# Attention values of sixteen heads in groups of four, the last four in pairs

## The diff under test

`values` takes a first head and a count of heads (two, unless told). In the loop, the turns h = 4, 8 and 12 run the values of heads h - 4 to h - 1 as one group behind one wait for the copies of all four; the turns 2, 6 and 10 run none; turn 14 runs those of heads 12 and 13 and the end those of 14 and 15, as before.

```diff
-                def values(h):
-                    pe.wait_ge(p_copied, h0 + h + 2)
-                    if h >= 8 and h % 4 == 0:
-                        pe.wait_ge(in_ready, PAIR0[stage_name] + h // 4 - 1)
-                    c = (h % 4) // 2
-                    pair = []
...
-                    for o, w, v in pair:
-                        T.matmul(o, v[0], w[:, 0:S], start=True, stop=False)
-                    for o, w, v in pair:
-                        T.matmul(o[:, P:S], v[1], w[:, S:SEG], start=False, stop=True).then_inc(pv_done, 1)
+                def values(first, count=2):
+                    pe.wait_ge(p_copied, h0 + first + count)
+                    if first >= 8 and first % 4 == 0:
+                        pe.wait_ge(in_ready, PAIR0[stage_name] + first // 4 - 1)
+                    for h in range(first, first + count, 2):
+                        c = (h % 4) // 2
+                        pair = []
...
+                        for o, w, v in pair:
+                            T.matmul(o, v[0], w[:, 0:S], start=True, stop=False)
+                        for o, w, v in pair:
+                            T.matmul(o[:, P:S], v[1], w[:, S:SEG], start=False, stop=True).then_inc(pv_done, 1)
...
-                    if h and h % 2 == 0:
+                    if h and h % 4 == 0:
+                        values(h - 4, 4)
+                    elif h == H - 2:
                         values(h - 2)
                 values(H - 2)
```

More of the change, by code:

```diff
@@ L2391, in weights_T @@
                     ins.then_inc(p_tr, 1)
-                def values(h):
-                    pe.wait_ge(p_copied, h0 + h + 2)
-                    if h >= 8 and h % 4 == 0:
-                        pe.wait_ge(in_ready, PAIR0[stage_name] + h // 4 - 1)
-                    c = (h % 4) // 2
-                    pair = []
-                    for odd in range(2):
-                        o = ps[DH * odd:DH * odd + DH, 4 + (h // 4) % 2, c * S:(c + 1) * S]
-                        pair.append((o, pt4[:, (h + odd) % 4], [vt[:, t, (h + odd) * DH:(h + odd + 1) * DH] for t in range(TT)]))
-                    for o, w, v in pair:
-                        T.matmul(o, v[0], w[:, 0:S], start=True, stop=False)
-                    for o, w, v in pair:
-                        T.matmul(o[:, P:S], v[1], w[:, S:SEG], start=False, stop=True).then_inc(pv_done, 1)
+                def values(first, count=2):
[5 more added lines that the diff above has]
+                        pair = []
+                        for odd in range(2):
+                            o = ps[DH * odd:DH * odd + DH, 4 + (h // 4) % 2, c * S:(c + 1) * S]
+                            pair.append((o, pt4[:, (h + odd) % 4],
+                                         [vt[:, t, (h + odd) * DH:(h + odd + 1) * DH] for t in range(TT)]))
+                        for o, w, v in pair:
+                            T.matmul(o, v[0], w[:, 0:S], start=True, stop=False)
+                        for o, w, v in pair:
+                            T.matmul(o[:, P:S], v[1], w[:, S:SEG], start=False, stop=True).then_inc(pv_done, 1)
                 def fill(h):
```

## The program it belongs to

```python
sc = q @ k.T * scale + bias          # ALiBi in the first layer, forget gates in the second
sc = where(key <= query, sc, -1e30)
p  = softmax(sc, axis=-1)            # 256 x 256
out[:, 64 * h:64 * h + 64] = p @ v   # 256 x 64
```

## Baseline

| | |
|---|---|
| median of 3 runs | 1179.75 us (1179.73 to 1179.77) |
| the profiled execution, its own time | 1179.67 us |
| its span in the profile | 1178.0 us |
| PE matmuls busy | 1156.1 us, 98% of the span |
| DVE busy | 860.3 us, 73% |
| ACT busy | 652.5 us, 55% |
| GpSimd busy | 74.3 us, 6% |
| granted TensorE clock, mean of the span | 0.998 of full speed |

### Profiler output for the unedited kernel

How to read it: one execution, slowest core, us unless ns; L and a number is a source line. 1 busy time by engine, 2 the same in 40 slices (tenths; PEclk the granted TensorE clock), 3 DMA queues, 4 the chain that set the end, 5 groups by cost and what they waited for, 6 DMA issues and landing times.

```text
span 1178.0 us, 17567 instructions
## 1 busy us (share of the span) xinstructions
PE 1156.1 (98%) x6735; PEld 1007.1 (85%) x6735; DVE 860.3 (73%) x1244; ACT 652.5 (55%) x904; POOL 74.3 (6%) x112
## 2 busy tenths in 40 slices
PE   8999999999999999999999999999999999999997
PEld 8897888888889888888888888888998888888896
DVE  6677798888867778988476765566986876655655
ACT  5555645655545555556575444456756766545453
POOL 9200011110000001110000000000000000000000
PEclk9999999999999999999999999999999999999999
DMA  8643699997463269997635565544651054655460
GB/s 271 223 139 118 224 337 354 329 314 253 141 198 125 73 217 350 349 329 253 215 114 191 196 212 179 189 157 148 197 182 69 31 193 136 214 190 203 165 209 36
DMA packets 143239, 236.33 MB, mean 201 GB/s; under 512 B 6357, under 2 KB 106950, under 8 KB 143174
## 3 DMA queue, kind: packets, MB, share of 16 engines
q1 hardware_dynamic: 130258, 196.47, 49.7%
q0 software_dynamic: 10400, 37.77, 8.6%
q10 hardware_dynamic: 2516, 1.22, 0.4%
HBM read 234.37 MB, written 1.05 MB: 200 GB/s over the span
## 4 chain that ended last, share of the span: by engine, by line
PE 83%; DVE 9%; ACT 4%; issue 2%; POOL 0%; ACTq 0%; DVEq 0%; POOLq 0%
PE ps L2531 16%; PE ps L2264 8%; PE ps L2534 8%; PE ps L2266 8%; PE ps L2268 8%; PE ps L2219 5%; DVE wlo L1225 3%; PE ps L2113 3%; PE ps L2121 3%; PE ps L2114 3%; ACT whi L650 2%; PE ps L2192 2%; PE ps L2194 2%; PE ps L2193 2%; PE ps L2370 1%
## 5 line engine op out<-in xcount | busy, mean ns | idle before, releaser
L1225 DVE TENSOR_TENSOR wlo<-raw,whi 128x2048 fp32r<-128x2048 f32 (+2 forms) x180 | 404.6, 2261 | 126.5 <-ACT whi L650 125.6
L650 ACT ACTIVATE whi<-raw 128x2048 fp32r<-128x2048 f32 (+2 forms) x180 | 338.1, 1890 | 112.0 <-PE ps L2268 48.6
L2531 PE MATMUL ps<-a,whi 128*128 128x512 f32 x1024 | 256.0, 392 | 1.3 <-DVE wlo L1225 1.3
L2531 PEld LDWEIGHTS ps<-a,whi 128*128 128x128 f32 x1024 | 186.6, 188 | 37.1 <-DVE wlo L1225 1.5
L2534 PEld LDWEIGHTS ps<-a,wlo 128*128 128x128 f32 x1024 | 139.7, 190 | 10.0
L2534 PE MATMUL ps<-a,wlo 128*128 128x256 f32 x1024 | 142.8, 282 | 0.0
L2264 PE MATMUL ps<-whi,hh 128*128 128x512 f32 x352 | 109.3, 392 | 0.4 <-DVE wlo L1225 0.4
L2266 PE MATMUL ps<-wlo,hh 128*128 128x512 f32 x352 | 108.7, 390 | 0.0
L2268 PE MATMUL ps<-whi,hl 128*128 128x512 f32 x352 | 108.6, 390 | 0.0
L1758 DVE SCALAR_TENSOR_TENSOR stage<-stage,cact 128x1024 f32<-128x1024 f32 x63 | 80.7, 1281 | 4.0 <-DMA stage<-in_w_ada_dram 2.4
L2266 PEld LDWEIGHTS ps<-wlo,hh 128*128 128x128 f32 x352 | 66.1, 188 | 14.2
(11 more groups left out here) (465 smaller groups left out, 2039.3 us busy)
## 6 DMA issues: line engine op xcount, KB each, us to landing
stage<-in_w_ada_dram POOLq DMA_DIRECT2D x72, 512.0 KB, 5.8
raw<-in_w_up_dram SPq DMA_DIRECT2D x32, 1024.0 KB, 7.0
raw<-in_w_down_dram SPq DMA_DIRECT2D x32, 1024.0 KB, 7.7
raw<-in_ffn_w_gate_dram SPq DMA_DIRECT2D x22, 1024.0 KB, 5.3
raw<-in_ffn_w_up_dram SPq DMA_DIRECT2D x22, 1024.0 KB, 5.3
raw<-in_ffn_w_down_dram SPq DMA_DIRECT2D x22, 1024.0 KB, 5.0
raw<-in_moba_w_qkv_dram SPq DMA_DIRECT2D x11, 1024.0 KB, 6.5
raw<-in_w_in_dram SPq DMA_DIRECT2D x10, 1024.0 KB, 5.1
```

The costliest lines, as they stand in the source:

```text
L650: A.activation(whi[:, s, 0:size], raw[:, s, 0:size], ACT.Copy).then_inc(w_hi, 1)
L1225: V.tensor_tensor(wlo[:, s, 0:size], raw[:, s, 0:size], whi[:, s, 0:size].bitcast(F32), ALU.subtract).then_inc(w_lo, 1)
L2531: T.matmul(bank(b + m), wh[:, c, m * P:(m + 1) * P], a2[:, c].rearrange("p k n -> p (k n)"), start=(c == 0), stop=False)
```

## Forecast, written ahead of the run

PE, busy 98% of the span, was taken to set the end. Waits of 3.48 us less 0.66 saved make 2.82 us per attention, twice 5.6 us: 1179.7 + 5.6 = 1185.3 us, 8-in-10 range 1181.3 to 1187.6 us.

## On the chip

The edit hardly moved the run time (+0.49%).

| | before | after |
|---|---|---|
| median, us | 1179.73 (5 runs, 1179.26 to 1179.77) | 1185.43 (5 runs, 1184.71 to 1185.76) |
| profiled execution: own time, span, us | 1179.67, 1178.0 | 1185.49, 1183.9 |
| T(2) to the last values, first attention, us | 59.39 to 108.16: 48.77 | 59.46 to 111.08: 51.62 |

The change makes the kernel 5.7 us slower: ratio 1.0049 (95% interval 1.0038 to 1.0060). The forecast was 5.6 us. Each attention is longer by 51.62 - 48.77 = 2.85 us (forecast 2.82). DVE and ACT now stand on the chain of waits with 12% and 6% of the span instead of 9% and 4%.

A forecast was written before the change was run, and what follows sets the result against it.

The forecast's parts named there:

- second pair in a group: PE's second pair of values inside a merged group costs 0.70 us, against 0.93 for a pair by itself.
- wait at T(4): PE reaches T(4) at 4.53 us without values(0), but normalise lets it start at 4.75: wait 0.22 us.
- wait at T(6): Turn 4, behind the first group: T(6) waits 0.86 us, ACT's delay of 2.27 less a slack of 1.41.
- wait at T(8): Turn 6, now without values: DVE's plain between split and normalise makes T(8) wait 0.82 us.
- wait at T(10): Turn 8, like turn 4: w_copy(8) waits for the group with the last split behind it; wait 0.86 us.
- wait at score(12): PE's score(12) waits 0.25 us for qk_copy, which stands behind normalise(10) on DVE.
- wait at score(13): PE's score(13) waits 0.47 us for exp(11), whose maximum follows qk_copy; values(8) used to fill that.
- saved by the groups, net: Three merged groups save 0.66 us an attention: 0.23 each for pairs 0 and 4, 0.20 for pair 8.
- The main step: Turn 4: w_copy(4) waits for the group, making DVE's split 2.27 us late, then normalise(6), and T(6) wait 0.86.
- the copies do not hold up ACT's other work: Rival: T(6), T(10) and score(12) do not wait, 0.8 us an attention, 1181.3 us; chance 0.12, including waits partly given back.
- DVE does not recover between two groups: Rival: lateness adds up or late splits delay SP's loads, another 0.86 us wait per attention, 1187.0 us and above; chance 0.10.
- the faster one: Rival: no waits and the merge pays, 1178.4 us, or 1175.7 at 0.66 per way in and out; chance 0.06.

The follow-up runs named there:

- e1: The change with a fifth buffer for the transposed probabilities, so that the copies do not wait for the group: 1181.01 us, 1.0010 to before.
- e3: The change with its four buffers, ACT's split of the even turns put ahead of w_copy: 1180.88 us, 1.0009 to before.
- e8: The kernel before, pairs in place, with w_copy(4) and w_copy(8) made to wait for values of heads 2 and 6: 1189.15 us, 1.0081 to before.
- e4: e1 with DVE's plain of turns 6, 10 and 14 moved to the end of the next turn: 1179.88 us, 1.0000 to before.
- e6: The change with only the third group (heads 8 to 11 in turn 12), all others in pairs, four buffers: 1179.98 us, 1.0002 to before.
- e7: The change with only the first group (heads 0 to 3 in turn 4), all others in pairs, four buffers: 1181.70 us, 1.0018 to before.
- e9: The kernel of e8 unchanged, run again for a profile of one more execution: 1189.53 us.
- e10: The kernel of e8 unchanged, run once more for a profile after e9: 1193.65 us.

## Looking back

### Why the prediction was right

By its own steps, with the rows of the timeline after (forecast, measured, us in the first attention):

| step | forecast | measured | from |
|---|---|---|---|
| second pair in a group | 0.70 | 0.65 | 1.45 - 0.80 |
| wait at T(4) | 0.22 | 0.19 | 66.52, 67.37 |
| wait at T(6) | 0.86 | 0.93 | 76.09, 77.68 |
| wait at T(8) | 0.82 | 0.79 | 84.80, 86.25 |
| wait at T(10) | 0.86 | 0.93 | 94.96, 96.55 |
| wait at score(12) | 0.25 | 0.32 | 96.55, 97.94, less 1.07 |
| wait at score(13) | 0.47 | 0.39 | 97.94, 99.76, less 1.43 |
| waits together | 3.48 | 3.55 | |
| saved by the groups, net | 0.66 | 0.70 | 3.55 - 2.85 |
| one attention | +2.82 | +2.85 | 51.62 - 48.77 |

The 0.70 is what is left over, and it hides two errors of the prediction that nearly cancel. Read directly, the second pair at 0.65 instead of 0.93 saves 0.28 us in each of the first two groups, and the third group saves some 0.25 (a pair and its way in, 0.90 there), 0.81 together. Against that, a T that had to wait is followed by its score after 3.25 to 3.27 us (67.37 to 70.64 at T(4)) instead of 3.21: some 0.05 for each of T(4), T(6) and T(8), 0.15 together, a term that the prediction had at nothing. The weights of such a T are loaded only when it starts (the load at 67.37 above), where T(4) before had them 0.2 us ahead (load at 67.85, matmul at 68.06). That the sum came out within 0.03 us is luck to this extent; the waits, each by itself, came out within 0.08.

The bound was right: PE sets the end, so its waits add to the time one for one. The second attention is longer by as much (51.61 us against 48.74), so the two make 5.7 us, and the medians differ by 5.7; nothing behind the attentions took any of it up or added to it. T(2) and the last values there, first in the kernel after, then in the one before:

```profile
363.94 0.49 PE L2390 MATMUL ps<-ident,work 128*128 128x128 f32 x3
...
415.55 0.65 PE L2405 MATMUL ps<-xn,stage 128*64 128x256 f32 x4
```

```profile
361.05 0.49 PE L2390 MATMUL ps<-ident,work 128*128 128x128 f32 x3
...
409.79 0.65 PE L2403 MATMUL ps<-xn,stage 128*64 128x256 f32 x4
```

The main step, that w_copy(4) would hold up ACT's split and through it DVE's normalise and T(6), is shown from three sides: without the wait (e1) and without the split behind it (e3) T(6) waits no more, and with the wait alone (e8) it waits without any group. That the price of the second pair hardly matters also held: as a shorter group it came out 0.05 cheaper, and T(6) and T(10) waited 0.07 longer. The steps for T(8) (plain in DVE's way, e4) and score(13) (e6, where it is the only wait left) are shown too. T(4) and score(12) have no run of their own. T(4)'s load names DVE's normalise as what it waited for; score(12) comes 1.08 us after T(10), without a wait, wherever T(10) does not wait (e1, e3, e7), and 1.39 where it does (the change, e8), and in e8 and e9 it waits for DVE line 1354, the qk_copy.

Of the rivals, "the copies do not hold up ACT's other work" fell with e1, e3 and e8; "DVE does not recover between two groups" with T(8) in e7 and the equal waits at T(6) and T(10); and the faster one with the row of the group: leaving out the way in and out saves 0.15 us between two pairs in a row (0.80 against 0.65) and some 0.13 around a pair that is gone (0.93 against 0.80), not the 0.66 of the idle weight load. That 0.66 took the 0.33 ahead of a pair for the way out too, where the load of the next T stands idle for 0.17 only. The Trainium skill, "TensorEngine Tiling (Array Packing)", section "Key Properties", says that a change of tiling mode drains the array. The rows agree that two changes fewer save time, 0.28 us for a merge of two pairs; they do not tell a drain from the loads of weights that come late with it.

### What to carry to other kernels

When work that frees a buffer is moved later, look not at the copy that needs the buffer but at what is queued behind that copy on its engine: here one more buffer, or the split put ahead of the copy, gave back three quarters of the loss. Work on the engine that sets the end is also the time in which the others catch up; before taking 0.9 us out of a turn, count the slack of each chain that has to be ready in the next one (1.41 us at T(6), by the prediction's sum, and 0.1 at T(8) here). A saving of up to 0.28 us for each group was real, and smaller than the waits that came with it (0.19 + 0.93 us for the first).

### What the runs showed of the hardware that was not expected

e8 was forecast at 1186.5 us; one of its executions took 1186.05, the other three 1188.67 to 1189.70, with the same kernel and at a slightly lower mean of the granted clock (0.995 to 0.997 against 0.998). The same kernel was run again for its profile, as e9 and e10.

> The kernel with the two late copies again, for a profile of one more execution: three of its four executions took 1188.7 to 1189.7 us at a mean granted clock of 0.995 to 0.997, the profiled one 1186.1 at 0.998. If the waits of 1.4 us at T(6) and T(10) let the granted clock fall for a moment, the profile of a longer execution shows one or more stretches of a few us at half clock behind these waits, worth about 3 us, and the same waits as the shorter one. If it is something else, the waits in the attentions are longer or the time goes elsewhere in the span at full clock.

> The same once more, since which of the two times an execution takes cannot be chosen: 1186 us with no stretch below full clock in the attentions, or about 1189 us with one.

They took 1189.53 and 1193.65 us. The waits are the same as in the shorter execution (PE waited 2.8 us in two waits of up to 1.42 us for DVE line 1398 in each attention). What differs is the granted clock. Stretches of 1 us of e9, the columns being the stretch, its length, busy time (and instructions) of PE, PEld, DVE, ACT, POOL, the granted clock as a share of full, DMA share and GB/s:

```profile
98.00:99.00 1.00, 0.85 (x5) 0.55 (x4) 0.97 (x5) 0.00 (x0) 0.00 (x0) 0.86 0.93 230
99.00:100.00 1.00, 1.00 (x4) 0.82 (x3) 0.36 (x4) 0.66 (x3) 0.00 (x0) 0.50 1.09 387
...
101.00:102.00 1.00, 1.00 (x5) 0.53 (x6) 1.00 (x3) 0.93 (x5) 0.00 (x0) 0.50 0.05 16
102.00:103.00 1.00, 1.00 (x11) 0.80 (x7) 0.11 (x1) 0.00 (x0) 0.00 (x0) 0.93 0.00 0
```

PE's timeline of e9 just ahead of it and in it:

```profile
97.09 0.55 PE L2390 MATMUL ps<-ident,work 128*128 128x128 f32 x3 [1.42 <-DVE work L1398]
...
98.48 0.54 PE L2457 MATMUL ps<-stage 65*128 65x128 f32 x2 [0.15 <-DVE stage L1354]
98.82 1.07 PE L2458 MATMUL ps<-stage 65*128 65x256 f32 x2
99.32 0.99 PE L2370 MATMUL ps<-whi,hh 128*128 128x512 f32 x1
```

For some 3.4 us from 98.8 on the clock was at half, 1.2 instead of 2.4 GHz (0.14 + 3 x 0.5 + 0.07 = 1.7 us lost; twice that, for two attentions, are the 3.5 us between e9 and the shorter execution), and the matmul of 512 columns behind score(12) took 0.99 us instead of 0.59 in e8. PE had been idle for 1.42 us before T(10) and shortly before score(12). The second attention has such a stretch too, in e9 from 406 to about 409 us (1.7 us lost again) and in e10 up to 416 us, and that is where most of e10's further 4 us are. In the profiled execution of e8, with the same waits, and in that of the change, with waits of 0.77 us, the granted clock is 1.00 throughout the attentions. Five of the six executions of this kernel were long; the 60 of the kernel before beside the experiments all took 1178.98 to 1180.62 us. So the fall goes with the late copies and their waits, but why the clock falls with the same waits in one execution and not in another, and after T(10) and not after T(6), these runs do not tell. A wait of PE can so come with a loss as large as itself: the waits of e8 were worth 6.7 us by the sum, and its executions took 6 to 14 us more than the kernel before.
